# Reordered loads and products in the mixer, the first expert's up-projection ahead of the rows by place, and matmuls with unread results, in a one-layer block with attention, state space and 32 experts

**Trace summary.** How to read it: one execution, slowest core, us unless ns; L and a number is a source line. 1 busy time by engine, 2 the same in 40 slices (tenths; PEclk the granted TensorE clock), 3 DMA queues, 4 the chain that set the end, 5 groups by cost and what they waited for, 6 DMA issues and landing times.

```text
span 1274.9 us, 16975 instructions
## 1 busy us (share of the span) xinstructions
PE 1161.4 (91%) x6973; PEld 593.1 (47%) x6973; DVE 282.7 (22%) x613; ACT 166.4 (13%) x360; POOL 133.6 (10%) x200
## 2 busy tenths in 40 slices
PE   5999999998999999989999899999799998899874
PEld 3665776856445444344543344443344442345332
DVE  3663784323210211101111111011002111011102
ACT  2201111202101111011011011011110110010001
POOL 4450776120000000000000000000000000000000
PEclk9998999997998999989999799999899999899887
DMA  9789434193899999999999999999999999999995
GB/s 350 249 315 353 165 129 171 66 388 132 363 379 422 419 422 422 420 421 404 421 420 421 421 421 414 420 421 420 420 415 416 420 421 421 420 414 421 420 421 238
DMA packets 88643, 465.93 MB, mean 365 GB/s; under 512 B 12451, under 2 KB 13608, under 8 KB 39412
## 3 DMA queue, kind: packets, MB, share of 16 engines
q1 hardware_dynamic: 86740, 460.27, 89.0%
q0 software_dynamic: 1568, 4.46, 1.1%
q10 hardware_dynamic: 256, 0.09, 0.0%
HBM read 463.72 MB, written 3.16 MB: 366 GB/s over the span
## 4 chain that ended last, share of the span: by engine, by line
PE 49%; SPq 30%; DMA 16%; issue 3%; DVE 1%; ACT 1%; ACTq 0%; POOL 0%; DVEq 0%; POOLq 0%
SPq L556 29%; DMA ring_w<-in_w_exp_out 10%; PE psum L762 9%; PE psum L1072 7%; PE psum L1175 4%; PE psum L1068 4%; PE psum L775 3%; PE psum L1077 3%; DMA ring<-in_w_ada 3%; PE psum L1004 2%; PE psum L1177 2%; PE psum L822 1%; PE psum L1209 1%; PE psum L1104 1%; PE psum L1207 1%
## 5 line engine op out<-in xcount | busy, mean ns | idle before, releaser
L1072 PE MATMUL psum<-ring_w,xe 128*64 128x512 f32 x960 | 210.6, 594 | 2.6 <-DMA ring_w<-in_w_exp_in 2.5
L1914 DVE TENSOR_SCALAR row_a<-psum 128x512 f32<-128x512 f32 (+1 forms) x37 | 22.1, 597 | 619.2 <-PE psum L1091 447.5
L1077 PE MATMUL psum<-ring_w,xe 128*32 128x256 f32 x1536 | 109.5, 432 | 37.8 <-DMA ring_w<-in_w_exp_in 34.2
L1072 PEld LDWEIGHTS psum<-ring_w,xe 128*64 128x64 f32 x960 | 67.0, 137 | 138.0 <-issue 128.0
L1177 PE MATMUL psum<-ring_w,aT 128*64 128x512 f32 x480 | 116.6, 609 | 5.0 <-DMA ring_w<-in_w_exp_out 4.5
L1068 PE MATMUL psum<-ring_w,xe 128*128 128x512 f32 x256 | 114.1, 598 | 3.9 <-DMA ring_w<-in_w_exp_in 3.9
L607 POOL TENSOR_SCALAR small<-small 128x1 f32<-128x1 f32 x6 | 1.5, 253 | 979.9 <-ACT row_g L1532 959.8
L1077 PEld LDWEIGHTS psum<-ring_w,xe 128*32 128x32 f32 x1536 | 49.4, 120 | 94.8 <-DMA ring_w<-in_w_exp_in 57.5
L762 PE MATMUL psum<-hT,ring 128*128 128x256 f32 x384 | 90.7, 393 | 1.6 <-DMA ring<-in_w_in 1.6
L1465 ACT ACTIVATE row_b<-row_a 128x512 f32<-128x512 f32 (+1 forms) x37 | 20.5, 554 | 535.2 <-DVE row_a L1914 535.2
L762 PEld LDWEIGHTS psum<-hT,ring 128*128 128x128 f32 x384 | 73.6, 195 | 16.2 <-issue 4.4
(11 more groups left out here) (312 smaller groups left out, 1026.5 us busy)
## 6 DMA issues: line engine op xcount, KB each, us to landing
ring_w<-in_w_exp_in SPq DMA_DIRECT2D x256, 1024.0 KB, 25.9
ring_w<-in_w_exp_out SPq DMA_DIRECT2D x128, 1024.0 KB, 26.5
ring<-in_w_ada SPq DMA_DIRECT2D x12, 2048.0 KB, 15.7
ring<-in_w_in SPq DMA_DIRECT2D x8, 2048.0 KB, 15.8
ring<-in_w_out SPq DMA_DIRECT2D x2, 2048.0 KB, 11.2
ring<-in_w_glu SPq DMA_DIRECT2D x1, 2048.0 KB, 7.9
ring<-in_w_att_out SPq DMA_DIRECT2D x1, 2048.0 KB, 8.3
ring<-in_w_ssm_out SPq DMA_DIRECT2D x1, 2048.0 KB, 10.4
```

The costliest lines, as they stand in the source:

```text
L1072: mm = pe.matmul(bank[b][64 * n:64 * n + 64, :], rows[:, k, :], w[:, FF * b + 512 * n:FF * b + 512 * n + 512], start=k == 0, stop=False, t ...
L1077: mm = pe.matmul(bank[0][32 * n:32 * n + 32, 256 * b:256 * b + 256], rows[:, k, :], w[:, FF * b + 256 * n:FF * b + 256 * n + 256], start=k ...
```

**Timings so far.**

- median of 3 executions: 1281.6 us (1278.81 to 1281.63)
- profiled execution, its own time: 1276.95 us
- span of the profile: 1274.9 us
- TensorE busy with matmuls: 1161.4 us, 91% of the span
- mean granted TensorE clock: 0.955
- DMA, all queues: 465.93 MB, mean 365 GB/s
- DMA busy tenths, 40 slices of the span: 9789434193899999999999999999999999999995

**Reference program.**

```python
mod = silu(c) @ w_ada + b_ada                      # 1024 x 6144, read in 12 column blocks
sh1, sc1, gt1, sh2, sc2, gt2 = split(mod, 6)
h = rms_norm(x, g_pre_mix) * (1 + sc1) + sh1
q, k, v, u, g_att, g_ssm = split(h @ w_in)         # 1024 x 4096, read in 8 column blocks
att = attention(q, k, v, rel_bias) @ w_att_out     # "ao"
y = gelu(s5_ssm(u, ...))
ssm = glu(y @ w_glu) @ w_ssm_out                   # "glu", "so"
merged = sigmoid(g_att) * att + sigmoid(g_ssm) * ssm
x = x + gt1 * rms_norm(merged @ w_out, g_post_mix) # "wo0", "wo1"
h = rms_norm(x, g_pre_ffn) * (1 + sc2) + sh2
top_val, top_idx = top_k(h @ w_router + b_router, 4)
# each expert e, on its tokens: gu = h @ w1[e] + b1[e]  (1024 x 2048)
#                               y  = swiglu(gu) @ w2[e] + b2[e]  (1024 x 1024)
x = x + gt2 * rms_norm(weighted sum over experts, g_post_ffn)
```

**Modification.**

- Loads: `ISSUE` gives an order of issue of its own; a block keeps the slot that its place in `MIX` gives. The block `u` comes in two halves, the second behind `sh1b`. `k` and `gt1b` are issued ahead of `gt1a`, `sh2a` ahead of `v`, `ga0` ahead of `sc2b`. `ao` and `glu` change places in `MIX`, so each takes the other's slot.
- Start: ScalarE squares the tokens first, VectorE scales them at once, and TensorE transposes them ahead of the first modulation block. The modulation products of `sc1b` and `sh1b` go between the first products of `u`. `inputs_to_states(0)` moves ahead of `ada_columns(9)`.
- Output side: the first product with `w_out` waits for the merged tokens pair by pair.
- Routing: the sums that bring rows and gates into the order of places (`by_place`) move behind the first of eight steps of the first expert's up-projection, with other PSUM banks.
- `unread(n, bank)` issues n matmuls of the identity with 512 columns, whose results nothing reads: 8 at the start, 8 around the first modulation blocks, 11 in the routing.

```diff
@@ -52,7 +52,10 @@
 
 
 MIX = ["sc1a", "sh1a", "u", "sc1b", "sh1b", "q", "gt1a", "k", "gt1b", "v", "sh2a", "sh2b", "sc2a", "sc2b",
-       "ga0", "ga1", "gs0", "gs1", "gt2a", "glu", "gt2b", "ao", "so", "wo0", "wo1"]
+       "ga0", "ga1", "gs0", "gs1", "gt2a", "ao", "gt2b", "glu", "so", "wo0", "wo1"]
+
+ISSUE = ["sc1a", "sh1a", "u", "sc1b", "sh1b", "u_rest", "q", "k", "gt1b", "gt1a", "sh2a", "v", "sc2a", "sh2b", "ga0", "sc2b",
+         "ga1", "gs0", "gs1", "gt2a", "ao", "gt2b", "glu", "so", "wo0", "wo1"]
 ADA = ["sc1a", "sh1a", "sc1b", "sh1b", "gt1a", "gt1b", "sh2a", "sh2b", "sc2a", "sc2b", "gt2a", "gt2b"]
 ADA_BANK = [6, 7, 6, 7, 6, 7, 0, 1, 2, 3, 0, 1]
 COLUMNS = [n for n, name in enumerate(ADA) if name[:2] in ("sc", "sh")]
@@ -119,7 +122,7 @@
 NTH = [SLOT_OF[:n + 1].count(SLOT_OF[n]) for n in range(len(LOADS))]
 PASSES = -(-(T - CAP["Q"]) // UNIT)
 FILLS = []
-for name in MIX[:MIX.index("glu")] + ["ao", "glu", "so"]:
+for name in MIX[:MIX.index("gt2a")] + ["ao", "glu", "so"]:
     if name in ("glu", "ao"):
         FILLS += [(name, b, "act") for b in range(4)]
     elif name == "so":
@@ -526,7 +529,12 @@
             sp.dma_start(cst[:, :], const[:, 0:C_HOT]).then_inc(const_in, 16)
             for a in range(TT):
                 sp.dma_start(xs[:, a, :], x[0, a * P:(a + 1) * P, :]).then_inc(x_in, 16)
-            for n, name in enumerate(MIX):
+            for name in ISSUE:
+                if name == "u_rest":
+                    sp.dma_start(slot(MIX.index("u") % MIX_SLOTS, 8)[:, 4:8, :],
+                                 source("u")[0][D // 2:D, :].rearrange("(k p) n -> p k n", p=P)).then_inc(stored, 16)
+                    continue
+                n = MIX.index(name)
                 s = n % MIX_SLOTS
                 if name == "q":
                     sp.dma_start(hot, const[0:BUCKETS + 1, C_HOT:C_HOT + N_HOT]).then_inc(b_rows_in, 16)
@@ -534,7 +542,7 @@
                         sp.dma_start(b_in[:, r, :, :], b[0].rearrange("(s a) p c -> (a p) s c", a=2)).then_inc(param_in, 16)
                     for r, cc in enumerate((ssm_c_re, ssm_c_im)):
                         sp.dma_start(c_in[:, r, :, :], cc[0].rearrange("(j g) c p -> (g c) j p", j=4)).then_inc(param_in, 16)
-                if name == "sh2a":
+                if name == "sc2a":
                     sp.wait_ge(bias_out, 16)
                     sp.dma_start(bias_rows[:, :, 0:N_HOT],
                                  bias_line.rearrange("h (o n) -> h o n", o=1).broadcast_to([HEADS, P, N_HOT])
@@ -547,6 +555,9 @@
                     else:
                         sp.wait_ge(fill_done, used_up(n - MIX_SLOTS))
                 src, k = source(name)
+                if name == "u":
+                    sp.dma_start(slot(s, k)[:, 0:4, :], src[0:D // 2, :].rearrange("(k p) n -> p k n", p=P)).then_inc(slot_in[s], 16)
+                    continue
                 sp.dma_start(slot(s, k), src.rearrange("(k p) n -> p k n", p=P)).then_inc(slot_in[s], 16)
 
             def load(n, e):
@@ -559,7 +570,7 @@
             first = slice(0, 1)
             for n in range(4):
                 load(n, first)
-            for name, s in (("ao", 1), ("so", 2), ("wo0", 3), ("wo1", 0)):
+            for name, s in (("glu", 1), ("so", 2), ("wo0", 3), ("wo1", 0)):
                 assert MIX.index(name) % MIX_SLOTS == s
                 sp.wait_ge(fill_done, used_up(MIX.index(name)))
                 n = SLOT_AT.index(2 * s)
@@ -586,7 +597,7 @@
             for a in range(TT):
                 sp.wait_ge(out_ready, a + 1)
                 sp.dma_start(out[0, a * P:(a + 1) * P, :], xs[:, a, :]).then_inc(stored, 16)
-            sp.wait_ge(stored, 16 * TT)
+            sp.wait_ge(stored, 16 * TT + 16)
 
 
         @block.gpsimd
@@ -710,7 +721,13 @@
                     pe.wait_ge(emptied_sem[who], count)
                 return bank[4 + f % 2]
 
+            def unread(n, out_b):
+
+                for _ in range(n):
+                    pe.matmul(out_b, ident, cst[:, 0:512], start=True, stop=True)
+
             pe.wait_ge(const_in, 16)
+            unread(8, bank[5])
             pe.wait_ge(vec_in, 160)
             pe.wait_ge(vrow_ready, 1)
             pe.transpose(bank[3][:, 0:108], vrow[0:108, :], ident[0:108, 0:108]).then_inc(vrow_turned, 1)
@@ -765,13 +782,15 @@
                         between()
                 mm.then_inc(fill_done, 1)
 
-            def tokens(name, a, lhs):
+            def tokens(name, a, lhs, merged=False):
 
                 s = MIX.index(name) % MIX_SLOTS
                 f = FILL[(name, a)]
                 out_b = free_bank(f)
                 w = slot(s, 8)
                 for k in range(KD):
+                    if merged and k % 2 == 0:
+                        pe.wait_ge(merged_ready, k // 2 + 1)
                     mm = pe.matmul(out_b[:, :], lhs[:, k, a * P:(a + 1) * P], w[:, k, :],
                                    start=k == 0, stop=k == KD - 1)
                 mm.then_inc(fill_done, 1)
@@ -791,22 +810,27 @@
                         mm = pe.transpose(bank[2 + r][:, j * P:(j + 1) * P], c_pad[:, r, j, :], ident)
                 mm.then_inc(bc_turned, 1)
 
-            ada_parts(0)
             for a in range(TT):
                 pe.wait_ge(normed, a + 1)
                 for k in range(KD):
+                    if a == 0 and k == 6:
+                        pe.wait_ge(vcol_ready, 1)
                     mm = pe.transpose(bank[k // 2][:, k % 2 * T + a * P:k % 2 * T + (a + 1) * P],
                                       xs[:, a, k * P:(k + 1) * P], ident)
                 mm.then_inc(h_turned, 1)
+            ada_parts(0)
+            unread(1, bank[5])
             ada_columns(0)
+            unread(4, bank[5])
             ada_parts(1)
+            unread(1, bank[5])
             ada_columns(1)
+            unread(2, bank[5])
 
             wu = slot(arrive("u"), 8)
             for half in range(2):
                 if half:
                     for n in (2, 3):
-                        ada_parts(n)
                         ada_columns(n)
                     pe.wait_ge(relb_ready, 16)
                     pe.wait_ge(b_rows_in, 32)
@@ -815,6 +839,11 @@
                 for b in range(2):
                     out_u = free_bank(FILL[("u", b)])
                     for m in range(2):
+                        if half == 0 and b == 1 and m == 1:
+                            ada_parts(2)
+                            ada_parts(3)
+                        if half and b == 0 and m == 0:
+                            pe.wait_ge(stored, 16)
                         for n, k in enumerate((4 * half, 4 * half + 2, 4 * half + 1, 4 * half + 3)):
                             if b == 0 and m == 0:
                                 pe.wait_ge((hT_ready, hT_act)[n % 2], 2 * half + n // 2 + 1)
@@ -896,6 +925,7 @@
             scores(1)
             ada_columns(8)
             ada_parts(9)
+            inputs_to_states(0)
             ada_columns(9)
 
             def values(h):
@@ -913,7 +943,8 @@
                           start=False, stop=True, tile_position=(0, r)).then_inc(pv_done, 1)
 
             for h in range(HEADS):
-                inputs_to_states(h)
+                if h:
+                    inputs_to_states(h)
                 if 0 < h < HEADS - 1:
                     scores(h + 1)
                 name = ("ga0", "ga1", "gs0", "gs1")[h // 2]
@@ -952,7 +983,6 @@
             arrive("so")
             for b in range(4):
                 features("so", b, 4, gluT)
-            pe.wait_ge(merged_ready, 4)
             arrive("wo0")
             arrive("wo1")
             def turn_x1(a):
@@ -974,8 +1004,8 @@
                                    start=k == 0, stop=k == KD - 1)
                 mm.then_inc(logit_done, 1)
 
-            for name in ("wo0", "wo1"):
-                tokens(name, 0, aoT)
+            tokens("wo0", 0, aoT, merged=True)
+            tokens("wo1", 0, aoT)
             tokens("wo0", 1, aoT)
             pe.wait_ge(ada_emptied, len(ADA))
             turn_x1(0)
@@ -986,12 +1016,15 @@
             pe.matmul(bank[3][:, 0:NE], tri, msk[:, 0, :], start=True, stop=True, skip_group_check=True)
             for v in (slice(NE, 2 * NE), slice(2 * NE, 3 * NE)):
                 pe.matmul(bank[3][:, v], ones, msk[:, 0, :], start=False, stop=False, skip_group_check=True)
+            unread(5, bank[2])
             turn_x1(1)
             logits(1)
+            unread(4, bank[2])
             pe.wait_ge(mask_ready, 2)
             pe.matmul(bank[3][:, NE:2 * NE], tri, msk[:, 1, :], start=False, stop=True, skip_group_check=True)
             pe.matmul(bank[3][:, 2 * NE:3 * NE], ones, msk[:, 1, :], start=False, stop=True, skip_group_check=True
                       ).then_inc(rank_done, 1)
+            unread(2, bank[2])
 
             def gather(n, out_b):
                 g, k0, k_n = ROUNDS[n]
@@ -1011,22 +1044,25 @@
                 if n == 0:
                     pe.wait_ge(rg_ready, 1)
```

(61 more changed lines are left out.)

**Outcome.** Change in run time: -0.59%.

The changed kernel takes 1269.96 us (median of 4, 1268.91 to 1272.4) beside 1280.2 us for the kernel before, now the median of 4. The ratio is 0.9941, with a 95% interval of 0.992 to 0.9961: about 5 to 10 us less, the 10 us of the medians lying at the edge. In the two profiled executions the span goes from 1274.9 us to 1270.4 us.

What follows compares the result with a forecast made beforehand. The prediction took the experts' weights (DMA) to bound the kernel from about 340 us, and TensorE from 120 us. Its terms, 7 + 4.7 + 1 + 3 + 1 = 16.7 us, led to 1266 us, allowing some given back; range 1256 to 1277 us.

Steps and rivals of the forecast that it cites:

- the term for `ao`: At the products with `ao`: in its new slot it lands early, ending the 3.02 us wait and slow start, 4.7 us.
- the start and the loads: Up to about 120 us: the new start and load order fill most of 6.4 us idle DMA, 7 us, an estimate.
- its rivals: Slower case: `gt1a` lands late ahead of `q`'s second half, unread matmuls run at low clock; about 1288 us, chance 0.05.
- the unread matmuls in the routing: If they hold the clock: 1.7 us at the second logits, as much again in transposes and first gather; 3 us.
- Waiting pair by pair for the merged tokens: On the output side, at the first product with `w_out`: about 1 us gained.
- The first expert ahead of the sums by place: Behind the routing: the first up-projection starts about 1 us earlier.
- nearly one for one: Experts' weights: pieces behind the first twelve wait for the experts' order, so the end moves with when it is known.

**Why the prediction was right in direction and range and wrong in two of its terms.**

The forecast was 1266 us, from five terms that added up to 16.7 us. Measured were 1269.96 us, about 10 us less than before by the medians and 5 to 10 us by the ratio. The direction, the range and the term for `ao` were right; the sum was too large, since the traces show 7.2 us up to the first expert product. That the time came out this near to the forecast is in part luck, as 1.7 us of the 7.2 stood in no term.

**The main cause of the gain is the slot of `ao`.** Before, `ao`'s slot was that of the last gate block, so it was loaded only when that was used up, and TensorE waited 3.02 us and then ran its first 32 matmuls in 8.83 us. The forecast was 3.02 + 1.73 = 4.7 us. In the changed kernel the wait is gone and the 32 take 6.91 us, a gain of 4.9 us. With `ao` and `glu` put back in each other's slots the kernel took 1274.17 us, and its ratio to the kernel before was 0.9982 in place of 0.9941: 5.2 us more, with 3 to 4 us open to either side. Its trace shows the wait again, with 4.1 us lost at this place.

**The step that failed is the start and the loads: 7 us forecast, and 3.1 us lost in its place.** The forecast took 6.4 us of idle DMA between 40 and 60 us as time to be won, and the 13.91 us of a `w_in` load as a wait. That is the load's time from issue to landing; TensorE stood 1.6 us for it. Waits of TensorE for the mixer's loads (us in all, times, longest), two rows of the kernel before and one of the changed:

```profile
PE psum L733 <- DMA ring<-in_w_ada: 4.6, 3, 3.0
PE psum L762 <- DMA ring<-in_w_in: 1.6, 1, 1.6
```

```profile
PE psum L750 <- DMA ring<-in_w_ada: 7.5, 2, 5.8
```

They were 6.2 us in all and are 7.5 us. The new order does fill the idle DMA between 40 and 60 us, from a share of 0.68 to 1.04. But between 60 and 80 us the share falls from 0.90 to 0.58, so the hole was moved and not removed. The forecast named the reason among its rivals but put nothing for it in the sum: TensorE's program has the product of `gt1a` between the two halves of `q`. With `gt1a` loaded last, TensorE stands 5.8 us for it and then runs its product in 3.64 us, which takes 1.92 us with the loads in the old order; the slot of `q` comes free later, so the load of `v` is issued later; and what waits for `v` to be used follows. The product in the chain of the changed kernel, and the issue of `v`:

```profile
64.37 3.64 PE psum L750 x16
```

```profile
75.84 0.37 SPq L561 DMA_DIRECT2D ring<-in_w_in  x1
```

With all loads put back in the old order and everything else of the change kept, the product starts at 57.84 us, and `v` is issued here:

```profile
67.12 0.37 SPq L561 DMA_DIRECT2D ring<-in_w_in  x1
```

That kernel reaches the first products from states to outputs at 136.7 us and the changed one at 143.2 us, and its first expert product comes 4.9 us earlier. It took 1265.26 us, at a ratio to the kernel before of 0.9906: 4.5 us less than the changed one, with 3 to 4 us open to either side. `gt1a` alone put back removed the wait at it but took 1269.09 us (ratio 0.9946): a later block, `sc2b`, still behind `ga0` in the queue, took 12.46 us to land where it took 9.15 us with the whole old order, and TensorE stood 4.4 us for it. `sc2b` alone put ahead of `ga0` did not help either (1271.81 us, ratio 0.9962), and TensorE still stood 6.9 us for `gt1a`. Of the three only the whole order paid. The Trainium skill says in "DMA: Bandwidth & Descriptors", section "Queues, rings and completion order", that on each DMA engine the descriptors of a queue are consumed in ring order; the longer landing behind `ga0` agrees with that. It does not explain all of it, as in the changed kernel `sc2b` goes behind `ga0` too and lands in 9.88 us.

The start itself does help. With the loads in the old order, the kernel differs from the one before, up to the first products from states to outputs, in the start (the halves of `u`, the early transposes, the unread matmuls there) and in the place of the first inputs to states. It reaches those products 3.4 us earlier (136.7 for 140.1 us). Which of these does it was not tried one by one. The 3.1 us lost are those of one trace; in two further kernels with the same order of loads the loss is 1.9 and 2.7 us.

**The second step that failed is the unread matmuls in the routing: 3 us forecast, nothing measured.** They do hold TensorE's clock: the second set of logits takes 1.94 us, where it took 3.61 us before and takes 2.78 us in the changed kernel without them; the first half of the gather takes 1.92 us and not 3.70 us. But they were counted as free. Without them the waits are 2.16, 1.80 and 0.90 us; they take 4.5, 3.7 and 2.0 us and run past the end of each wait. From the end of the products with `w_out` to the end of the product that puts the experts in order it was 18.1 us before and is 17.8 us, which leaves 0.3 us of the forecast 3. With all eleven taken out the clock fell to 0.50, this stretch took 17.1 us, and the kernel took 1269.58 us (ratio 0.9943), no difference in time. The Trainium skill says in "TensorE: Matmul & The Clock Gate", section "What's actually happening", that a gate sets the clock by how busy the array has been; the 0.50 behind the waits agrees, and so does 1.00 with the fillers.

**The small terms were about right.** Waiting pair by pair for the merged tokens was put at 1 us and gave 1.5 us (the start of the products with `w_out` went from 1.8 to 3.3 us ahead). The first expert ahead of the sums by place was put at 1 us: between the end of the product that puts the experts in order (318.91 us) and the first expert product (320.55 us) lay 1.6 us before, and nothing now; 0.7 us of it goes back behind the first step, where the sums now stand.

**The clock at the last product with `w_out` was in no term.** It took 8.66 us before and 6.95 us in the changed kernel, 1.7 us of its lead. Whether the change earns it is open: with the same products and the same waits ahead, the kernel with the old order of loads took 8.64 us there, and the one with `gt1a` alone put back ahead of `k` 8.64 us too, while all four traces with `gt1a` issued last show 6.95 or 6.96 us.

**The end did follow the experts' stream.** The forecast let the end move nearly one for one. The first expert product came 7.2 us earlier, the last piece of weights landed 5.3 us earlier, and the span is 4.5 us shorter. In all seven traces (the two kernels and five variants of the changed one) that piece lands 940 to 942 us behind the first expert product, so a gain or a loss there arrives at the end to within 2 us.

In sum of the traces, up to the first expert product: +3.1 (start and loads) - 4.9 (`ao`) - 1.5 (merged tokens) - 0.3 (the first three products with `w_out`) - 1.7 (clock) - 1.9 (routing: 1.6 the sums by place, 0.3 the rest) = -7.2 us.

**What to carry to other kernels.**

A ring of slots fed by one queue is a chain: before a load is moved ahead, look up which product the block that falls behind stands in front of, and which slots that product holds; idle DMA that moves from one stretch to the next is worth nothing. Let the loads follow the order in which TensorE uses them, and change which slot a late block takes, as with `ao`, rather than the order. Matmuls that only keep the clock up are to be counted at their own length: what runs past the end of the wait that they fill is taken from what they save, which here left nothing.

**What the runs showed of the hardware.**

TensorE's granted clock did not follow the local waits alone. In seven traces TensorE runs the same instructions around the last product with `w_out` and stands idle for 0.5 us ahead of the logits in front of it. That product took 6.95 or 6.96 us in four of them and 8.64 to 8.66 us in three. The four are the kernels that load `gt1a` behind `k` and `gt1b`; the three are the kernel before, the changed kernel with the old order of loads, and the one with only `gt1a` put back ahead. Whether that order is the cause is open. The stretches, first of the changed kernel, then of the one with the old order of loads (length, TensorE busy and instructions, clock, DMA share, GB/s):

```profile
284.00:288.00 4.00, 3.46 (x23) 1.00 0.40 125
288.00:292.00 4.00, 4.00 (x15) 1.00 0.95 397
```

```profile
280.00:284.00 4.00, 3.90 (x19) 0.76 0.94 381
284.00:288.00 4.00, 4.00 (x9) 0.81 0.34 139
```

So a gain of 1 to 2 us that rests on the clock behind one short wait cannot be put down to a change from one trace.
